# A sampled stage with its table loaded early and its products reordered, and a mixing stage with three landing buffers

## The diff under test

The gate table of the sampled tokens (gb) is loaded in the recurrence, at its chunk 3. The order of the sampled stage's products changes: those that need no state come ahead of the first product with it. The state's decay is made in place, with a table of spread operands for each head; the second state is loaded when the first has landed, and its decay, its last products, additions and store are cut or moved, the last three into halves. In the mixing stage, w_out lands in three buffers and not two, the two norm columns (ow, yw) are loaded ahead of the weights, and what waited for four constants waits for these two; the other two (w2r, wr) are counted with xt. Some semaphores are merged, which changes no order. Cut to its core:

```diff
 # recurrence, loads
+                if c == 3:
+                    sp.dma_start(ahead.gb[:], g_dram[:, TP:T].partition_broadcast(P)).then_inc(ahead.gb_loaded, 16)
 # sampled, loads and stores
-            sp.dma_start(gb[:], g_dram[:, TP:T].partition_broadcast(P)).then_inc(gb_loaded, 16)
             sp.dma_start(S[:], io["state_gdn"]).then_inc(state_moved, 16)
+            sp.dma_start(skip[:], io["d_skip"]).then_inc(skip_loaded, 16)
+            sp.wait_ge(state_moved, 16)
             sp.dma_start(SS[:], io["state_ssd"]).then_inc(sstate_moved, 16)
...
-            wait(v, "ss1")
-            sp.dma_start(io["new_ssd_s"], SS[:]).then_inc(sstate_moved, 16)
+            for half in range(2):
+                seqs = slice(4 * half, 4 * half + 4)
+                wait(v, f"ss1_{half}")
+                sp.dma_start(io["new_ssd_s"][:, seqs], SS[:, seqs]).then_inc(sstate_moved, 16)
 # sampled, VectorE: the decays
-            decay(0)
-            decay(1)
+            wait(p, "o_state")
+            for h in range(HA):
+                tt_(S[:, :, h, :], S[:, :, h, :], last_of(h).to_broadcast([P, NSEQ, DK]), ALU.mult)
...
-            spread_w(0)
-            spread_w(1)
-            spread_xdd(0)
+            for h in range(HA):
+                tt_(spread[:, h], w[:, h, :].unsqueeze(1).to_broadcast([TS, NSEQ, DK]),
+                    seq_of.to_broadcast([TS, NSEQ, DK]), ALU.mult)
+            spread_xdd(0, 0, NSEQ)
+            dve.wait_ge(sstate_moved, 16)
+            wait(p, "sy_state")
+            last = eb[:, R_SSD:R_Q, :].rearrange("p h (b t) -> p b h t", t=LSEQ)[:, :, :, LSEQ - 1:LSEQ]
+            tt_(SS[:], SS[:], last.to_broadcast([P, NSEQ, HB, PB]), ALU.mult)
 # sampled, VectorE: after the first state's additions (SS's decay stood here before)
+            for half in range(2):
+                wait(p, f"sds0_{half}")
+                spread_xdd(1, 4 * half, 4)
             wait(v, "ss_decayed")
             for g in range(GB):
-                wait(p, f"sds{g}")
-                for j in range(4):
...
-                if g == 0:
-                    spread_xdd(1)
+                for half in range(2):
+                    wait(p, f"sds{g}_{half}")
+                    for j in range(2 * half, 2 * half + 2):
...
 # sampled, TensorE
-            pe.wait_ge(state_moved, 16)
-            wait(v, "kg")
-            with_states(tall(0), kg)
             wait(v, "mt")
             prod(sq_(6), mt, M)
             prod(sq_(5), M, mt)
-            wait(a, "ks_state")
-            turn(wide(7), kst2, full)
...
-            wait(v, "rhs")
+            pe.wait_ge(state_moved, 16)
+            wait(v, "kg")
+            with_states(tall(0), kg)
+            wait(v, "m2t")
             prod(sq_(7), m2t, m2)
             prod(sq_(5), m2, r0)
+            wait(a, "ks_state")
+            wait(a, "m4")
+            turn(wide(7), kst2, full)
             wait(v, "qkt")
             with_states(tall(4), qg)
 # mixing
+    LAND = 3
...
-                if n >= 2:
-                    sp.wait_ge(w_lo, n - 1)
+                if n >= LAND:
+                    sp.wait_ge(w_lo, n - LAND + 1)
...
             load_z(0)
-            chunk(0)
-            load_yc(0)
-            chunk(1)
-            load_xt(0)
             sp.dma_start(ow[:], io["onorm_a"]).then_inc(consts, 16)
             sp.dma_start(yw[:], io["onorm_b"]).then_inc(consts, 16)
-            sp.dma_start(w2r[:], io["norm2_row"].partition_broadcast(P)).then_inc(consts, 16)
-            sp.dma_start(wr[:], io["w_router"]).then_inc(consts, 16)
-            for n in range(2, KD):
+            chunk(0)
+            chunk(1)
+            load_yc(0)
+            chunk(2)
+            load_xt(0)
+            sp.dma_start(w2r[:], io["norm2_row"].partition_broadcast(P)).then_inc(xt_loaded, 16)
+            sp.dma_start(wr[:], io["w_router"]).then_inc(xt_loaded, 16)
+            for n in range(LAND, KD):
                 chunk(n)
...
-                dve.wait_ge(consts, 64)
+                dve.wait_ge(consts, 32)
```

## The computation

```python
def gdn_chunked(q, k, v, beta, g, S0):       # sampled: one chunk of 8 tokens a sequence
    ...
    A = jnp.eye(c, dtype=q.dtype) + jnp.einsum('bnhid,bnhjd->bnhij', kb, k) * dec * strict
    sol = lax.linalg.triangular_solve(A, rhs, left_side=True, lower=True, unit_diagonal=True)
    ...
        w = u - jnp.einsum('bhck,bhkv->bhcv', wk, S)
        o = jnp.einsum('bhck,bhkv->bhcv', qg_c, S) + jnp.einsum('bhij,bhjv->bhiv', qk_c, w)
        S = jnp.exp(gl)[..., None, None] * S + jnp.einsum('bhck,bhcv->bhkv', kd_c, w)
def ssd_chunked(xdt, g, Bh, Ch, h0):
    ...
        return jnp.exp(gl)[..., None, None] * h + ds, h
    y = y_diag + jnp.einsum('bnhis,bnhps->bnhip', Ch * jnp.exp(G)[..., None], h_starts)
def token_mixers(...):
    ...
    o_a = rmsnorm(o_a, onorm_a_w) * jax.nn.silu(z_a)
    y_b = rmsnorm(y_b * silu(z_b), onorm_b_w)          # by group
    mixed = jnp.concatenate([o_a, y_b, y_c], axis=-1)
    out = jnp.einsum('blm,md->bld', mixed, w_out)
```

## The kernel as it stood

| stretch | what | PE busy | DVE busy | PE clock | DMA share |
|---|---|---|---|---|---|
| 780 to 830 | end of the recurrence | 45.78 of 50 | 33.63 | 1.00 | 0.24 |
| 830 to 842 | sampled: loads, first products | 4.22 of 12 | 4.26 | 0.50 | 0.83 |
| 842 to 895 | sampled: products with the states | 51.48 of 53 | 14.83 | 0.50 | 0.08 |
| 895 to 937 | sampled: states added and stored | 27.49 of 42 | 22.69 | 0.50 | 0.24 |
| 937 to 962 | mixing: up to the first output product | 7.07 of 25 | 14.01 | 0.50 | 0.62 |
| 962 to 1010 | mixing: tiles 0 and 1 | 39.52 of 48 | 27.58 | 0.85 | 0.62 |
| 1010 to 1178 | mixing: the other tiles | 162.48 of 168 | 73.78 | 0.98 | 0.29 |

### Its profile

How to read it: one execution, slowest core, us unless ns; L and a number is a source line. 1 busy time by engine, 2 the same in 40 slices (tenths; PEclk the granted TensorE clock), 3 DMA queues, 4 the chain that set the end, 5 groups by cost and what they waited for, 6 DMA issues and landing times. The chain is left out here.

```text
span 1572.1 us, 22657 instructions
## 1 busy us (share of the span) xinstructions
PE 1396.8 (89%) x8385; PEld 1246.3 (79%) x8385; DVE 947.4 (60%) x1307; ACT 624.2 (40%) x917; POOL 308.8 (20%) x328
## 2 busy tenths in 40 slices
PE   7899999999999769999997944999984999999990
PEld 5899999999999549998996813888863788888870
DVE  4579666421334227777662446555428899999973
ACT  5231212121001154454541004332322888888874
POOL 0011111100000026546430000100001333333321
PEclk9999999999999879999995556999985999999995
DMA  5011122223111253543513036523315699899948
GB/s 203 27 41 40 40 82 83 105 83 105 60 54 42 81 128 66 100 97 70 111 34 141 1 155 194 169 81 119 95 50 205 215 278 276 266 277 275 269 78 270
DMA packets 113207, 199.12 MB, mean 127 GB/s; under 512 B 63292, under 2 KB 84028, under 8 KB 108004
## 3 DMA queue, kind: packets, MB, share of 16 engines
q1 hardware_dynamic: 97556, 140.70, 28.6%
q0 software_dynamic: 15568, 57.37, 13.3%
HBM read 202.12 MB, written 49.41 MB: 160 GB/s over the span
## 5 line engine op out<-in xcount | busy, mean ns | idle before, releaser
L98 PE MATMUL c_ps<-hn_lo,c_whi 128*128 128x368 f32 x936 | 177.9, 332 | 5.6 <-DVEq L182 5.6
L98 PE MATMUL c_ps<-hn_hi,c_wlo 128*128 128x368 f32 x936 | 177.5, 332 | 0.0
L98 PE MATMUL c_ps<-hn_hi,c_whi 128*128 128x368 f32 x936 | 176.6, 331 | 0.0
L98 PEld LDWEIGHTS c_ps<-hn_lo,c_whi 128*128 128x128 f32 x936 | 160.8, 189 | 5.8 <-issue 5.8
L2233 DVE TENSOR_TENSOR e_winlo<-e_win,e_winhi 128x2048 fp32r<-128x2048 f32 x66 | 151.2, 2292 | 20.9 <-ACT e_winhi L2161 18.8
L98 PEld LDWEIGHTS c_ps<-hn_hi,c_wlo 128*128 128x128 f32 x936 | 160.8, 189 | 0.0
L98 PEld LDWEIGHTS c_ps<-hn_hi,c_whi 128*128 128x128 f32 x936 | 159.8, 188 | 0.0
L82 ACT CAST c_whi<-c_w 128x1024 fp32r<-128x1024 f32 x40 | 42.1, 1052 | 227.5 <-PE c_ps L98 227.5
L2161 ACT CAST e_winhi<-e_win 128x2048 fp32r (+1 forms) x66 | 122.7, 1914 | 5.5 <-DMA e_win<-in_w_gate_up 4.6
L2074 POOL DMA_INDIRECT x_rows<-e_ys,idx_out x33 | 81.8, 2478 | 146.7 <-ACT e_ys L2186 146.7
L526 DVE SCALAR_TENSOR_TENSOR c_y<-c_raw,c_taps,c_y 128x1128 f32<-128x1128 f32 x60 | 83.6, 1394 | 6.1 <-DVE c_y L522 0.2
(11 more groups left out here) (477 smaller groups left out, 2792.1 us busy)
## 6 DMA issues: line engine op xcount, KB each, us to landing
e_win<-in_w_gate_up SPq DMA_DIRECT2D x33, 2048.0 KB
e_wdn<-in_w_down SPq DMA_DIRECT2D x33, 1024.0 KB
c_w<-in_w_in SPq DMA_DIRECT2D x40, 512.0 KB, 3.3
rc_eb<-g_rows SPq DMA_DIRECT2D x10, 1040.0 KB, 5.9
o_land<-in_w_out SPq DMA_DIRECT2D x8, 768.0 KB, 5.5
x_rows<-o_land POOLq DMA_DIRECT2D x12, 512.0 KB, 4.5
rc_gb<-g_rows SPq DMA_DIRECT2D x10, 507.0 KB
kv<-in_xT SPq DMA_DIRECT2D x4, 1104.0 KB, 9.7
```

The source lines that it names most:

```text
L98: mm = pe.matmul(dst, left(x, k), right(z, k), start=(n == 0 and k == 0), stop=(n == 2 and k == ks - 1))
```

## Timing with the edit

New time over old: 0.9876, so faster.

The changed kernel takes 1556.86 us, the median of 4 runs (1555.51 to 1557.20), against 1575.55 us of the kernel before in the same comparison: ratio 0.9876, 95% interval 0.9857 to 0.9896. The profiled executions have spans of 1572.1 us before and 1555.5 us after.

| | before | after | difference |
|---|---|---|---|
| up to the sampled stage | 830.85 | 838.28 | +7.43 |
| sampled stage | 105.71 | 90.33 | -15.38 |
| mixing stage | 240.89 | 232.91 | -7.98 |
| experts | 394.65 | 393.98 | -0.67 |

A forecast was written before the change was run, and what follows sets the result against it. The tensor engine's order, at granted clock 0.50, was taken to set the pace. Gains of 12.3 us (sampled stage) and 9 (mixing stage) make 21.3, less 1 for the early table: 1556 us, 8 in 10 between 1549 and 1564.

The forecast's parts named there:

- 12.3 us in the sampled stage: Sampled stage: total gain from the gap between passes (4.3), the 4.84 us wait, additions (1.2) and store (2).
- Between the two passes over the states: Sampled stage: five groups of small products move ahead of the first state product, taking 4.3 of 7.1 us off the path.
- the first pass would start no later: Sampled stage: the moved small products fill idle time while the state is on its way, so no delay.
- Halves take away the 4.84 us: Sampled stage's end: halves remove the last product group's 4.84 us wait for the spread table.
- Additions (1.2 us): Sampled stage's end: halves take away half of the 2.5 us of additions after the last group, 1.2 us.
- store (2.4, forecast 2): Sampled stage's end: the store, alone on the path for 6.7 us, becomes half as long behind the last addition: 2 us.
- first product 4 us: Mixing stage: norm columns first let the gate start earlier; weight splits then hold the vector engine, so 4 us gained.
- later weights 5 us: Mixing stage: with three landing buffers later weights stop waiting one by one, about 5 us more ahead of the second half.
- the total of 9: Mixing stage: total gain of 9 us, from the first output product and the later weights.
- TensorE is the limit from there on: Mixing stage, from the second half on: the tensor engine is the limit, with 9 us counted for the stage.
- 1 us for the table loaded inside the recurrence: Recurrence: the early table load, among that stage's own loads, costs 1 us, taken off the gain.
- The other side: Load stalls the recurrence's chunk; first mixing tiles stay at clock 0.50, two costing 10 us each: 1581 us; slower, chance 0.03.

## Afterwards

### Why the prediction came out right, and where its steps missed

The forecast was 1556 us (1549 to 1564), the kernel takes 1556.86. It counted 12.3 us in the sampled stage, 9 in the mixing stage and 1 lost in the recurrence, 20.3 us in all; the profiled executions show 15.4, 8.0, 7.4 lost ahead of the sampled stage and 0.7 in the experts, 16.6 in all, and the medians 18.7. So misses of opposite sign cancel in part, and that the time comes within 1 us is luck: with the early load the recurrence took between 0.8 and 6.8 us more than the 257.0 without it.

- **Main cause: the sampled stage, 15.4 us shorter (105.71 to 90.33).** Of the 3.0 us above the forecast, 2.1 lie in pieces that it put at nothing (1.26 ahead of the first pass over the states, 0.16 in the passes, 0.69 behind the second). With the changed recurrence and sampled stage and the old mixing stage the kernel took 1567.11 us, ratio 0.9931; the whole change has 0.9876. So by the times the first two stages bring 0.7% of the time and the mixing stage's own edits about 0.55%, some 11 and 8.7 us; the first is the 15.4 us less what the recurrence gives back, 4.0 in the mean.
- **Between the two passes over the states: right, but not what the order alone is worth.** The prediction took 4.3 us off this gap, and it fell from 7.11 to 2.68. It added that the first pass would start no later. It starts 1.26 us earlier than before, and yet 1.46 us later than it could: with the products put back behind the first pass but the table still early, the first pass started at 8.22 us and not 9.68, and the stage was only 2.5 us longer. With the new order but the table loaded at the stage the first pass started at 15.16 us, later than the 10.94 before the change, and the stage was 5.5 us longer. So the order pays here only with the table loaded early.
- **"Halves take away the 4.84 us", for which TensorE's last group of products waited on the spread table: the step credits the wrong edit for half of it.** With the spread table, the additions and the store in one piece again, the wait for the table was 2.47 us. So 2.4 us went because the table is now made ahead of the additions on VectorE and not behind them, and 2.5 us through the halves. The trace before agrees: additions of 2.48 us stood right ahead of the table there (2.27 us), while the second state's decay had ended at 914.20, before the products that the additions waited for (915.30). Additions (1.2 us) and store (2.4, forecast 2) came as forecast; at the stage's end the halves together were worth 6.4 us.
- **The store in halves.** 1 MB took 3.8 us to land and 2 MB 6.3. The Trainium skill (DMA: Bandwidth & Descriptors, "Anatomy of one DMA — SWDGE (gpsimd) path") gives a DMA of GpSimd's path a fixed part of about 2.0 us beside the part that grows with the bytes. These stores are on the sync engine's queue. From their two durations, 2.5 us for the second MB leaves 1.3 us fixed, an estimate; a store of 256 KB of the prompt's state on this queue took 2.0 us, against 1.9 by it, so the form fits there too. By this estimate the fixed part is why half a store is more than half as long.
- **Mixing stage: first product 4 us, later weights 5 us, both right; the total of 9 a little too large.** The first product came 4.16 us earlier. With two landing buffers and everything else changed the second half started at 42.31 us; with three it is 37.27, 5.0 us. Of the 9.6 us ahead of the second half 8.0 are kept: that TensorE is the limit from there on, as the prediction had it, left out 0.54 us of that half and 1.07 us of idle GpSimd at the stage's end.
- **The term that was mis-sized: 1 us for the table loaded inside the recurrence.** It costs 2.6 to 3.4 us in the chunk that carries it, in each of five profiled executions, and the recurrence was 4.0 us longer in the mean than without it (7 us in the changed kernel's own profile). The prediction gave no row for the 1 us and did not ask what stands behind the load on its queue: the next chunk's tables, from which GpSimd makes that chunk's decays. VectorE's part of that wait had ended 3.65 us earlier. With the load behind the last chunk's loads, chunk 3 took 24.04 us, the recurrence 257.18 and the kernel 1554.04. The Trainium skill (DMA: Bandwidth & Descriptors, "Queues, rings and completion order") says that on each DMA engine descriptors are consumed in ring order; the trace agrees: the early load, issued at 655.52, landed 7.3 us later, and GpSimd started on the tables issued behind it at 666.30, 13.95 us after the chunk's issue and not 10.53.
- **The other side did not come.** The prediction feared that the load stalls the recurrence and that the mixing stage's first tiles stay at half clock, 1581 us. The stall came, with the 2.6 to 3.4 us above; the mixing stage's clock did not stay low: 0.93 of full speed granted over the stage, 0.90 before. The 1581 us do not follow either: two tiles of 10 us each on top of 1556 make 1576.

Open: the rest of the recurrence's loss is TensorE's granted clock, and why it fell is not shown. Chunk 4, the one behind the load's, took 27.4 us in two of the five executions with the early load, at a clock of 0.81 over the chunk, and 24.4 to 24.6 in the other three, at 1.00 and once 0.93; in the three executions without the load the clock was 1.00. Where the two chunks meet, TensorE was busy for 4.00 of 4 us without the load and for 2.72 to 3.44 with it. So the clock fell only where the load had left TensorE idle, but not each time, and whether the idle time brings the fall on is open. Chunk 0 took 31.5 us in two executions, in which the clock was at 0.50 for 6.8 us at a stretch, and 32.7 to 33.1 in six, in which it was so for 10.2 us, with or without the load.

### What to carry to other kernels

The load that was moved out of an idle place into a busy stage cost what the engine behind the next load on its queue lost, 2.6 to 3.4 us, and not the 7.3 us until it landed: ask which engine waits for what stands behind such a load, and put it where nothing does. When several edits hit one wait, read what ended the wait before and after: here the order of two operations on VectorE did as much as cutting them in halves. The sampled stage's end (last product, additions, store, barrier) was on the path in full length, and cutting it in two took about half off the additions and 2.4 of the store's 6.3 us.

### What the runs showed of the hardware that was not expected

TensorE's granted clock can differ between executions of the same work. At the start of the sampled stage, after the same 4.1 us of idle time and the same small products, it was 0.50 (1.2 GHz) in the changed kernel; in the run with the stage's end in one piece it was 0.50 for the first 5 us, 1.00 (2.4 GHz) from 838.0 to 841.0 us, on average 0.74 over the next 7 us and then 0.50. The first 64 products with the states took 10.79 us there and 13.82 otherwise, in a part that the edit does not touch. In both kernels the rest of the stage ran at 0.50 although PE was busy for 32.42 of 33 us in the changed one. In the recurrence's chunk 4 the clock fell to 0.50 for 10.2 us in the changed kernel, after 4 us in which PE was busy for 2.73; in the run with two landing buffers PE was busy for 2.73 of the corresponding 4 us too, and the clock stayed at 1.00. Three microseconds of a stage in a single profile may be this and not the edit.
